# Attention weights transposed by VectorE and DRAM instead of TensorE, with score steps over four PSUM banks

**Trace summary.** How to read it: one execution, slowest core, us unless ns; L and a number is a source line. 1 busy time by engine, 2 the same in 40 slices (tenths; PEclk the granted TensorE clock), 3 DMA queues, 4 the chain that set the end, 5 groups by cost and what they waited for, 6 DMA issues and landing times.

```text
span 1205.4 us, 17525 instructions
## 1 busy us (share of the span) xinstructions
PE 1192.3 (99%) x5768; PEld 975.9 (81%) x5768; DVE 695.8 (58%) x1078; ACT 443.1 (37%) x801; POOL 824.3 (68%) x597
## 2 busy tenths in 40 slices
PE   8999999999999999999999999999999999999997
PEld 6887888788878887788888878887888798878886
DVE  6786327633753375688658842574257434749853
ACT  6435423541454236100253463145314531450011
POOL 4787387738772977579749863875497549766791
PEclk9999999999999999999999999999999999999999
DMA  7334533443353336474244362526252614265722
GB/s 241 102 119 136 147 112 107 145 129 121 97 161 111 122 100 171 157 263 163 79 160 136 101 178 78 166 74 193 71 162 86 194 53 157 89 190 196 240 88 70
DMA packets 119950, 164.60 MB, mean 137 GB/s; under 512 B 73696, under 2 KB 77536, under 8 KB 119520
## 3 DMA queue, kind: packets, MB, share of 16 engines
q1 hardware_dynamic: 97104, 119.56, 31.8%
q10 hardware_dynamic: 22800, 44.46, 11.8%
HBM read 122.05 MB, written 25.17 MB: 122 GB/s over the span
## 4 chain that ended last, share of the span: by engine, by line
PE 97%; DVE 2%; DMA 0%; issue 0%; ACT 0%; POOLq 0%; POOL 0%; SPq 0%; DVEq 0%; ACTq 0%
PE proj L1281 57%; PE proj L1390 10%; PE score L1533 4%; PE turn L1533 4%; PE score L1445 2%; PE turn L1455 2%; PE mbank L1462 2%; PE score L1446 2%; PE obank L1462 2%; PE mbank L1533 2%; PE obank L1533 2%; PE proj L1299 1%; PE obank L1481 1%; PE score L1413 1%; PE turn L1425 1%; PE obank L1478 1%
## 5 line engine op out<-in xcount | busy, mean ns | idle before, releaser
L513 POOL TENSOR_TENSOR wl<-raw_w,wh 128x512 fp32r<-128x512 f32 x350 | 500.3, 1450 | 34.5 <-POOL wh L504 31.7
L1281 PE MATMUL proj<-hh,wh 128*128 128x512 f32 x1016 | 400.9, 395 | 0.5 <-DVE big L1216 0.5
L504 POOL TENSOR_SCALAR wh<-raw_w 128x1024 fp32r<-128x1024 f32 x176 | 214.7, 1220 | 269.3 <-issue 95.9
L1281 PE MATMUL proj<-hh,wl 128*128 128x512 f32 x1016 | 396.4, 390 | 0.0
L1281 PE MATMUL proj<-hl,wh 128*128 128x512 f32 x1016 | 395.9, 390 | 0.0
L1281 PEld LDWEIGHTS proj<-hh,wh 128*128 128x128 f32 x1016 | 190.8, 188 | 40.3 <-issue 1.3
L1281 PEld LDWEIGHTS proj<-hh,wl 128*128 128x128 f32 x1016 | 190.7, 188 | 40.4
L1281 PEld LDWEIGHTS proj<-hl,wh 128*128 128x128 f32 x1016 | 190.9, 188 | 38.3
L628 ACT ACTIVATE six<-big 128x512 f32<-128x512 f32 x23 | 14.4, 627 | 193.6 <-DVE big L1216 190.8
L1028 DVE TENSOR_TENSOR group<-big,group 128x512 f32<-128x512 f32 x24 | 37.5, 1613 | 71.8 <-ACT big L726 71.5
L1067 DVE CUSTOM_DVE_ANT_0 six<-score,lmask 128x512 f32<-128x512 f32 x64 | 42.6, 683 | 57.9 <-PE score L1446 57.8
(11 more groups left out here) (251 smaller groups left out, 1943.4 us busy)
## 6 DMA issues: line engine op xcount, KB each, us to landing
raw_w<-weights SPq DMA_DIRECT2D x174, 512.0 KB, 3.4
gate_scratch<-gstage ACTq DMA_DIRECT2D x48, 256.0 KB, 2.5
six<-gate_scratch ACTq DMA_DIRECT2D x16, 768.0 KB, 5.1
big<-big ACTq DMA_DIRECT2D x64, 128.0 KB, 3.7
yh<-yh ACTq DMA_DIRECT2D x64, 128.0 KB, 2.4
big<-turn_scratch SPq DMA_DIRECT2D x64, 128.0 KB, 3.2
turn_scratch<-w SPq DMA_DIRECT2D x8, 512.0 KB, 4.3
turn_scratch<-group SPq DMA_DIRECT2D x8, 512.0 KB, 3.3
```

The costliest lines, as they stand in the source:

```text
L504: pool.tensor_scalar(wh[:, slot, :, :], src, 1.0, 1.0, ALU.mult, ALU.mult).then_inc(pool_high.sem, 1)
L513: ins = pool.tensor_tensor(wl[:, slot, half, :], src[:, half, :], wh[:, slot, half, :].bitcast(F32), ALU.subtract)
L1281: last = pe.matmul(dst, a[:, slot, k, :], b[:, k, :], start=(k == 0 and a is wh and b is hh), stop=(k == KT - 1 and a is wl))
```

**Timings so far.**

| | before |
|---|---|
| median of three runs | 1210.57 us (1210.53 to 1213.64) |
| the profiled execution's own time | 1207.28 us |
| its span in the profile | 1205.4 us |
| TensorE matmuls busy | 1192.3 us, 99% |
| TensorE weight loads busy (beside the matmuls) | 975.9 us, 81% |
| VectorE busy | 695.8 us, 58% |
| ScalarE busy | 443.1 us, 37% |
| GpSimd busy | 824.3 us, 68% |
| share of TensorE in the chain that ended last | 97% |
| granted TensorE clock, mean | 0.998 |

**Computes.**

```python
# B, per head: two softmax maps, subtracted
s = jnp.einsum('bhtqd,bhtkd->bhtqk', qblk, k) * scale
p = jax.nn.softmax(s, axis=-1)
w = p[:, :, 0] - lam * p[:, :, 1]
return jnp.einsum('bhqk,bhke->bhqe', w, v)
...
# C, per head and dilation: softmax over a window, then the mean over the dilations
p = jnp.exp(s - lse[..., None])
o = jnp.einsum('bhrnql,bhrnld->bhrnqd', p, vb)
```

**Change tried.** All 12 units of a group go the way of VectorE and DRAM, in six pairs through three buffers; TensorE's transposes and ScalarE's copies out of PSUM are gone. ScalarE scales each unit in place. A block's 128 queries are now every second token of 256, so that a pair's two units interleave and DRAM rows are read back in runs of 256 elements. Score steps 2, 4 and 6 write the two banks that the transposes had used, and wait for exponentials one step earlier than before. The first mean stands after the seventh score step, and B's values after the eighth. VectorE's order of work and the mask table follow.

```diff
+UNITS = 12
+PAIRS = UNITS // 2
+PAIR_BUFFERS = 3
+ROWS_AHEAD = 2 * P + 1
...
+def query_block(t, b):
+
+    first = 2 * P * (b // 2) + b % 2
+    return t[:, first:first + 2 * P - 1:2]
...
-        lmask = sb("lmask", [P, 2 * S - P])
+        lmask = sb("lmask", [P, S + ROWS_AHEAD])
         gmask = sb("gmask", [P, 2, P], U32)
+        pair_spare = sb("pair_spare", [P, 2, 2, S])
...
+        def score_bank(j):
+
+            return (turn if j // 2 in (2, 4, 6) else score)[j % 2]
...
+            return t.rearrange("p n s -> p (n s)").rearrange("p (c k j n) -> p k c j n", c=4, k=QB, n=2)[:, :, :, :, n]
...
+        def keys_of(t, k):
+
+            return t.rearrange("p k s -> p (k s)").rearrange("p (a k e) -> p a k e", a=8, k=QB)[:, :, k, :]
...
-            return group[:, 8:10, :] if m == 1 else w
...
+            return (w, pair_spare[:, 0, :, :], pair_spare[:, 1, :, :])[m % PAIR_BUFFERS]
...
-                sp.dma_start(turned_d[m, :, :, :].rearrange("x p j -> p x j"), pair_buffer(m)[:, :, :].rearrange("p n s -> p (n s)").rearrange(
-                    "p (x j) -> p x j", j=64)).then_inc(sent[m].sem, 16)
+                sp.dma_start(turned_d[m, :, :], pair_buffer(m)[:, :, :].rearrange("p n s -> p (n s)")).then_inc(sent[m].sem, 16)
...
                 sp.wait_ge(*sent[m].at(G, 16))
-                weights = paired(wt1 if u < 8 else wt)
+                weights = by_pair(wt1 if m in (2, 3) else wt)
                 for c in range(4):
-                    sp.dma_start(weights[32 * c:32 * c + 32, u % 4 // 2, :, :].rearrange("i k (a j) -> i (k a) j", j=64),
-                                 turned_d[m, QB * c:QB * c + QB, :, :].rearrange("x (a i) j -> i (x a) j", i=32)).then_inc(back.sem, 16)
+                    sp.dma_start(weights[32 * c:32 * c + 32, m % 2, :, :],
+                                 turned_d[m, :, :].rearrange("(a i) (c e) -> i c a e", a=4, c=4)[:, c, :, :]).then_inc((back_b if m < 2 else back_c).sem, 16)
...
+                        if j == 13:
+                            send(L * NG + i, 0)
+                            bring(L * NG + i, 0)
+                        if j == 14:
+                            send(L * NG + i, 1)
+                            send(L * NG + i, 2)
+                            bring(L * NG + i, 1)
                         if j == 15:
-                            send(L * NG + i, 0)
-                    send(L * NG + i, 1)
-                    bring(L * NG + i, 0)
-                    bring(L * NG + i, 1)
+                            send(L * NG + i, 3)
+                            bring(L * NG + i, 2)
+                    send(L * NG + i, 4)
+                    bring(L * NG + i, 3)
+                    send(L * NG + i, 5)
+                    bring(L * NG + i, 4)
+                    bring(L * NG + i, 5)
...
-                    def turned(u):
-                        act.wait_ge(*turn_done.at(G, BY_PE.index(u) + 1))
-                        if u == 8:
-                            act.wait_ge(*out_done.at(G, 3))
-                        part = wt[:, :, u * P:u * P + P] if u < 4 else paired(wt)[:, u % 4 // 2, :, u % 2 * P:u % 2 * P + P]
-                        act.activation(part, turn[u % 2][:, :].rearrange("p (k q) -> p k q", k=QB),
...
                     exp(1)
+                    high_parts(1)
+                    copy_high(1)
                     for u in range(4):
                         exp(2 * u + 2)
                         exp(2 * u + 3)
+                        scale(u)
                         if u == 0:
-                            high_parts(1)
                             act.wait_ge(*out_done.at(G, 1))
                             act.activation(mbank[:, :], obank[:, :], ACT.Square).then_inc(sq_done.sem, 1)
                             act.activation(sq_high, obank[:, :], ACT.Square).then_inc(sq_high_done.sem, 1)
-                        turned(u)
-                        if u == 0:
-                            copy_high(1)
                             tanh_gate(2, "cg")
                         if u == 1:
                             copy_low(1)
                         if u >= 2:
                             merge_gate(u - 2)
+                    scale(4)
+                    exp(10)
+                    scale(5)
+                    exp(11)
+                    scale(6)
+                    exp(12)
+                    scale(7)
+                    exp(13)
+                    merge_gate(2)
+                    scale(8)
+                    exp(14)
+                    scale(9)
+                    exp(15)
+                    scale(10)
+                    scale(11)
                     act.wait_ge(*out_done.at(G, 3))
                     act.activation(sqb[:, :], obank[:, :], ACT.Square).then_inc(sq_done.sem, 1)
                     act.wait_ge(*out_done.at(G, 2))
                     act.activation(sq_high, obank[:, :], ACT.Square).then_inc(sq_high_done.sem, 1)
...
-                    exp(13)
+                    merge_gate(3)
...
                     act.activation(rr[:, :, :], rr[:, :, :], ACT.Exp, scale=-0.5).then_inc(r_done.sem, 1)
-                    turned(8)
-                    turned(9)
-                    merge_gate(3)
-                    exp(14)
-                    exp(15)
-                    turned(10)
                     merge_gate(4)
-                    turned(11)
                     merge_gate(5)
...
-                        dve.wait_ge(*scaled.at(G, VIA.index(u) + 1))
+                        dve.wait_ge(*scaled.at(G, u + 1))
...
+                        if u % 2 == 0 and u // 2 >= PAIR_BUFFERS:
+                            dve.wait_ge(*sent[u // 2 - PAIR_BUFFERS].at(G, 16))
...
                     dve.wait_ge(*b_parts.at(G, 1))
+                    inverse(0)
                     row_max(2)
                     row_max(3)
-                    weights(0)
+                    turn_32(0)
                     for u in range(1, 4):
-                        weights(u)
+                        inverse(u)
+                        row_max(2 * u + 2)
+                        row_max(2 * u + 3)
                         if u == 1:
+                            silu(2, "cg")
+                        turn_32(u)
+                    for u in range(4, 10, 2):
+                        inverse(u)
+                        row_max(u + 6)
+                        inverse(u + 1)
+                        row_max(u + 7)
+                        turn_32(u)
+                        turn_32(u + 1)
+                        if u == 4:
                             dve.wait_ge(*sq_done.at(G, 1))
                             dve.wait_ge(*sq_high_done.at(G, 1))
                             dve.tensor_tensor(sq_low, mbank[:, :], sq_high.bitcast(F32), ALU.subtract).then_inc(sq_low_done.sem, 1)
                             dve.scalar_tensor_tensor(y[:, i, :], obank[:, :], sc[:, 3:4], sg[:, 0, :], ALU.mult, ALU.mult).then_inc(y_read.sem, 1)
-                        row_max(2 * u + 2)
-                        row_max(2 * u + 3)
-                        if u == 1:
-                            silu(2, "cg")
-                    inverse(4)
-                    row_max(10)
-                    turn_32(4)
+                    inverse(10)
+                    turn_32(10)
+                    inverse(11)
+                    turn_32(11)
                     dve.wait_ge(*sq_done.at(G, 2))
                     dve.wait_ge(*sq_high_done.at(G, 2))
                     dve.tensor_tensor(sq_low, sqb[:, :], sq_high.bitcast(F32), ALU.subtract).then_inc(sq_low_done.sem, 1)
                     dve.scalar_tensor_tensor(y[:, NG + i, :], obank[:, :], sc[:, 4:5], sg[:, 1, :], ALU.mult, ALU.mult).then_inc(y_read.sem, 1)
-                    inverse(5)
-                    row_max(11)
-                    turn_32(5)
-                    inverse(6)
-                    row_max(12)
-                    row_max(13)
-                    turn_32(6)
-                    inverse(7)
-                    turn_32(7)
-                    weights(8)
-                    row_max(14)
-                    weights(9)
-                    row_max(15)
                     dve.wait_ge(*r_done.at(G, 1))
                     dve.wait_ge(*y_read.at(G, 2))
                     grp.did(dve.tensor_tensor(y[:, i, :], y[:, i, :], rr[:, 0, :], ALU.mult))
                     dve.tensor_tensor(y[:, NG + i, :], y[:, NG + i, :], rr[:, 1, :], ALU.mult).then_inc(ab_normed.sem, 1)
-                    weights(10)
-                    weights(11)
                     dve.wait_ge(*out_done.at(G, 5))
-                    h0, h1 = rows_of(0), rows_of(1)
-                    for b in range(QB):
-                        dve.scalar_tensor_tensor(tokens(y[h0, 2 * NG + i, :], b), by_token(mbank[h0, :], b), 0.5, tokens(sg[h0, 2, :], b), ALU.mult, ALU.mult)
-                    dve.scalar_tensor_tensor(y[h1, 2 * NG + i, :], mbank[h1, :], 0.5, sg[h1, 2, :], ALU.mult, ALU.mult).then_inc(y_read.sem, 1)
```

(165 more changed lines are left out.)

15 lines of the change are left out of this document (1 added, 14 removed).

**Estimate beforehand.** TensorE was taken to bound the kernel: 1210.6 us, less 27 for the removed transposes, plus 8 for stalls before C's values, gave 1191 us, range 1178 to 1214.

**After the run.** New time over old: 1.0075, so slower.

The changed kernel takes 1219.52 us (median of six executions; 1215.66 to 1223.16) against 1210.24 us before (six; 1209.29 to 1213.64): a ratio of 1.0075, 95% interval 1.0047 to 1.0103. It is slower by 9 us, above the forecast range.

The account below looks back on a forecast made before the run.

Parts of the forecast that it names:

- What the transposes were worth: TensorE, eight blocks of four transposes per group: 0.42 us a block, 27 us in all; near 1183 us without new waits.
- What bounds the kernel: Whole kernel: TensorE, busy 99% of the span, bounds it; what leaves it counts unless a new wait takes its place.
- When the last turn ends: VectorE, end of each group: last turn 32 to 36 us after the second score step of the stretch begins.
- The tail behind the last turn: Before C's values: write about 4.3 us, four issues, read 3.2 us; last weights at 41 to 45 us.
- a stall of about 1 us per group: TensorE before C's values: 0 to 3 us per group, most likely 1 us, 8 us in all.
- The strongest way to the other side: Before C's values: VectorE slowed by GpSimd traffic and queued sends cost 5 us per group, 1224 us; slower: chance 0.20.

**Why the prediction was wrong.**

The main cause of the measured outcome is the round trip of each group's last pair of weights through DRAM: after VectorE's last turn the pair is written and read back, and C's values, the 16 matmuls that end a group, need it. TensorE waits for it 26.5 us in all, and over the matmuls that follow the wait the granted clock falls, which costs another 13.7 us (42.9 us for C's values in place of 29.2). With the last two pairs read from DRAM rows that were already there (so that C's second head was given the first head's weights), the kernel took 1183.64 us instead of 1219.52: both losses were gone together, and nothing else took their place.

Point by point:

- **What the transposes were worth: right.** The prediction took 0.42 us for a block of four, 27 us in all, and 1183 us without new waits. The run without the wait for the last pairs took 1183.64 us, 25.3 us less than the kernel before beside it.
- **What bounds the kernel: right.** It said that TensorE bounds the kernel and that a removed share counts unless a new wait takes its place; one did.
- **When the last turn ends: right.** It was estimated at 32 to 36 us after a score step begins, from which TensorE's own work to C's values was put at about 42 us. In the group read (the third) that step begins at 331.65 us and the last turn ends at 363.94, 32.3 us later; the work is 42.4 us (331.65 to 374.00). The slower sum on VectorE (1.43 us against 0.75 alone) did not carry the outcome.
- **The tail behind the last turn: the step that failed first.** The prediction took the tail at about 9 us, of which 4.3 us for the write and 3.2 for the read, and put the last weights at 41 to 45 us, so that a stall of about 1 us per group, 8 us in all, went into the sum. Measured in the group read are 1.9 us in which the queue still issues the reads of another pair, which the sum put at nothing, 6.2 us for the write, 1.3 us of issues and 3.4 us for the read: 12.9 us. The weights came at 45.1 us, just past the end of the stretch given, while the sum took its middle; over all groups the stall is 3.3 us on average, outside the 0 to 3 us forecast. Putting the write ahead of those reads brought the wait to 18.8 us and the time to 1207.19 us, so the queue's order is one part of it. Writing in shorter pieces left the write at 5.9 us and the time at 1217.54 us, so the length of the pieces is not. A write of the same size and form took 2.6 us earlier in the same group, where it ran nearly alone, so the load beside it goes with its length; no run took that load away, and that it is the reason is not shown.
- **The clock: missing in the sum, the second step that failed.** The prediction priced the wait and nothing after it. In the stretch read, the clock was granted in full before and after, and at a mean of 0.68 over C's values; they took 5.35 us instead of 3.65. That DMAs running beside them are not the reason is shown by the run with twelve matmuls added to fill the wait: in one group the DMA share over the values was 0.91, the clock 1.00 and the values 3.65 us, and the kernel took 1210.57 us, 8 to 9 us less. The Trainium skill, in "TensorE: Matmul & The Clock Gate", section "What's actually happening", says that a gate lets the array run at 1.2 or 2.4 GHz by how busy it has lately been; the trace agrees, with 0.68 over the values behind the idle stretch and 1.00 on either side.
- **The strongest way to the other side: its cost right, its parts not.** It put a wait of 5 us per group before C's values, and 1224 us. Measured are 3.3 us of wait and 1.7 us of slower matmuls per group, so that the 5 us agree by luck. It named the one queue rightly as a reason, but blamed VectorE's chain as well, and that was on time.

The account of the profiled spans: 64 blocks of four transposes at 0.44 us, as they stand in full pipelines before the change (four transposes begin at 335.64 us and the matmul behind the next starts at 336.31, of which 0.23 is its own pitch), are 28 us less; 26.5 us of wait, 13.7 us of slower values and 1.2 us of small waits at B's values and the first mean are more. That makes 13 us of the measured 16.0. Another 3.0 us are in two groups of matmuls at the beginning of a layer (11.0 and 10.1 us after, 9.9 and 8.2 us before), which the change doesn't touch. They are back at 9.9 and 8.3 us in the profiled run without the wait for the last pairs; why they differ is open.

**What to carry to other kernels.**

Work moved off the bounding engine is worth its full time only if the engine has other work until the last piece of the detour is back: add up the whole tail behind the last producer (place in the issuing queue, write, issues, read), at the durations that it will have with the added traffic, and compare it with the work left at that place. Where a read needs what a write has just put into DRAM, the two stand in series, as the Trainium skill's "DMA: Bandwidth & Descriptors", section "Rules for kernel authors", requires (wait for the first DMA's semaphore before issuing the second); in the group read, the read's issue began 0.02 us after the write had landed. A short wait of TensorE in a dense stretch should be priced with the matmuls that follow it: here half as much again as the wait itself.

**What the runs showed of the hardware that was not expected.**

- Idle times of 2.3 to 4.9 us in front of C's values lowered the granted clock over them in all eight groups of the changed kernel, and 16 matmuls that take 3.65 us took 5.04 to 5.77. The length of the wait alone does not decide it: with the write put ahead, four groups kept 3.65 us behind waits of 1.5 to 2.0 us, and with shorter pieces one kept it behind 2.55 us, but behind 1.9 us the values took 5.35 us both there and in the run with added matmuls. What decides is open.
- The last write of 512 KB in a group took 5.8 to 6.4 us in rows of 4 KB and 5.5 to 6.1 us in pieces of 1 KB, and a write in 4 KB rows took 2.6 us earlier in a group, where it was nearly alone. The kernel before wrote in pieces of 256 bytes and took 3.3 to 4.9 us, with 245 to 290 GB/s moved by all DMAs in the meantime in place of 318 to 373.
- The time of the kernel with the write put ahead spread from 1197 to 1217 us over ten executions, more than that of any other kernel here; the mean granted clock went with it, 0.996 in the fastest and 0.987 in one of 1214 us.
